# The start of a residual block reordered, one more weight buffer in its expert stage, and filler products between

## The chip, the cores and the metric

The kernel runs on one core of a Trainium2 chip. Its time is the device time of one execution in microseconds, and the time before is the median of three runs. The five engines of the core are TensorE (PE in the profile), VectorE (DVE), ScalarE (ACT), GpSimd (POOL) and SyncE (SP). Each works through its own list of instructions in order and waits on semaphores for the others. Transfers are issued from the lists of SP and of ScalarE and are carried by the same DMA engines.

## The reference, cut to what matters

The block takes x of 256 tokens by 1024 channels, all in float32. The first half normalises x, projects it with `w_in` into ten parts, runs two token mixers on them, merges them by gates and adds the result to x. The second half routes each token to 4 of 32 experts.

```python
xn = rms_norm(h, norm_mix_w[l])
z = xn @ w_in[l]                     # rg_x, rg_y, q, k, v, z, b_raw (16), a_raw (16), two gates
...
beta = sigmoid(b_raw)
g = -exp(gdn_A_log[l]) * softplus(a_raw + gdn_dt_bias[l])
...
h = h + mix @ w_out[l]
hn = rms_norm(h, norm_ffn_w[l])
logits = hn @ router_w + router_b    # top 4 of 32, softmax over the four
gu = xb @ w_gu[e] + b_gu[e]          # each expert: 1024 -> 2048 -> 1024
hid = (up + 1.0) * (gate * sigmoid(1.702 * gate))
y = hid @ w_down[e] + b_down[e]      # weighted and added to h
return rms_norm(h, norm_final_w)
```

`rms_norm(x, w)` is x times the reciprocal root of its mean square per token, times w per channel.

## The kernel before

The kernel is written out by hand. Every engine's order is fixed in the source, and `Steps` objects number the points at which one engine may wait for another. Tokens lie in two tiles of 128.

*Start.* SP issues the two tiles of x, the constants `C` (identity, triangles, ones) and the key weights (lines 415 to 420). ScalarE issues `V` (norm weights in columns), `R`, `W_ba` and `W_r` (lines 1021 to 1024), then squares x and sums it per token (L1033). VectorE makes the mean square (L1280), GpSimd its power -1/2 (L1845), and VectorE scales x by it with tokens in partitions (L1288). TensorE transposes the result, 16 blocks of 128 by 128 (L564); VectorE takes them out of PSUM and multiplies the norm weights in (L1294), which gives `xnT` with channels in partitions. TensorE then makes b_raw and a_raw with 32 columns of `W_ba` (L576). It waits for `W_ba` and `W_r` together, on one semaphore. After that come the key projections, `keys`, whose products are in `pair` (L584). VectorE's softplus (L1303 to L1341) runs beside the first keys, and `cumulative` on TensorE (L613) needs it.

*Mixers and merge.* Projections and heads follow on TensorE, with weights loaded by SP into slots of `ring` as they come free. `heads` is a second buffer for what the heads need; `mixT` holds the merged mix.

*Router stage.* `out_run(n, f, a, b)` (L877) multiplies tile n of the mix with half f of `w_out`, over channel blocks a to b, four runs in all. VectorE adds the residual (`add_projection`, L1670) and weighs by the norm (`weigh`, L1676); TensorE transposes h (`turned`, L889), VectorE takes it out (`evacuate`, L1686), and TensorE makes the logits (`routed`, L895). VectorE picks the four experts (`choose`, L1693 to L1712), and small products with triangles give each token its place (L914, L937 to L939). `gather` (L925) packs expert 0's tokens into 64 rows in two halves, one per token tile; ScalarE copies them out (L1237), TensorE transposes them (L931), ScalarE copies again (L1239), and the first turn can start.

*Experts.* A `turn` handles one expert: 72 products for gate and up with its bias (L979; 4 per block of channels, each product in two passes), the next expert's gather, the last one's scatter (L955), transposes and 32 products down (L1004). Four turns make a round, and a loop runs the rounds. Each expert's weights come in six pieces of 2 MB: four for gate and up, two for down. A piece is loaded into one of eight homes, six in `ring` and two in `heads`; `HOMES` gives the order. Piece i goes to home i mod 8, and `fill_piece` (line 518, its issue at L527) waits until TensorE has used what lay there (`piece_used`). The first eight wait for what `released` names: the pieces i = 0 to 3 go where the merge's weights or the heads lay, 4 and 5 wait for the last merge products, 6 and 7 (homes 4 and 5) for the last run of output products (`out_used`). SP's list is in order, so a piece that waits holds up those behind it. ScalarE's list loads `row_ffn`, `b_down`, `b_gu` and `row_final` at the lines 1216 to 1234.

*End.* The last scatter, the final norm on ScalarE, VectorE and GpSimd, and two stores.

Of the kernel before, what the change touches and what calls it, by code (L numbers as in the profile page):

```python
# [16 lines left out]
ALU = mybir.AluOpType  # L17
# [3 lines left out]
P = 128  # L21
# [95 lines left out]
def build(nc, x, vec, row, con, w_rg, w_rgg, w_ba, w_gdn, w_gates, w_bg, w_br, w_out, ffn_rows,  # L117
          moe_gu, moe_down, b_gu, b_down, out):
    ctx = ExitStack()
    with ctx:  # L120
# [11 lines left out]
        mixT = sb("mixT", [P, KT, T])  # L132
# [8 lines left out]
        heads = sb("heads", [P, 4 * (3 + T) + 64 * P])  # L141
# [56 lines left out]
        half_pow = sb("half_pow", [P, 4])  # L198
        root = sb("root", [P, NT * QKH])
# [37 lines left out]

        x_loaded, con_loaded = [sem(f"x_loaded{n}") for n in range(NT)], sem("con_loaded")
# [6 lines left out]
        piece_loaded = [sem(f"piece_loaded{s}") for s in range(len(HOMES))]  # L245
        piece_used = [sem(f"piece_used{s}") for s in range(len(HOMES))]
# [6 lines left out]
        A_dve = Steps(sem("a_dve"), ["pow", "root", "ms0", "pad", "ms1", "xn0", "xn1", "ev0", "ev1", "ev2", "ev3"])  # L253
        A_pe = Steps(sem("a_pe"), ["tr0", "tr1", "tr2", "tr3"])
# [45 lines left out]
        O_pe = Steps(sem("o_pe"), ["out00", "out01", "out10", "tr0", "tr1", "tr2", "router0", "pos0", "tr3", "router1",  # L300
# [4 lines left out]
        O_dve = Steps(sem("o_dve"), ["Y0", "gp0", "h00", "hw00", "h01", "hw01", "ms0", "h10", "hw10", "ev0", "ev1", "ev2"]  # L305
# [40 lines left out]
        def piece(s):  # L346
            flat_ = ringf if s < NPIECE else heads
            o = (s if s < NPIECE else s - NPIECE) * PIECE
            return flat_[:, o:o + PIECE]
# [11 lines left out]

        xa, ta, ti, L, yraw = cqk, thq, thv, cv, zraw
# [15 lines left out]
        row_final = mixT[:, :, :].rearrange("p k t -> p (k t)")[:, 0:D]  # L378
# [5 lines left out]
        squared = [ogf[:, 3072 + 512 * f:3072 + 512 * (f + 1)] for f in range(2)]  # L384
        bgu = xnT[:, :, :].rearrange("p k t -> p (k t)")[0:2 * NE, 0:D]
# [24 lines left out]
        def _(sp):  # L410
# [6 lines left out]
            sp.dma_start(C[:, :], con).then_inc(con_loaded, 16)  # L417
# [1528 lines left out]
```

## Time and profile before

| | us |
|---|---|
| median of three runs (1445.77 to 1449.64) | 1447.4 |
| the profiled execution, its own time | 1447.81 |
| its span, first to last instruction | 1446.0 |
| TensorE busy in the span | 1381.5 |
| VectorE / ScalarE busy | 434.8 / 219.1 |
| mean granted TensorE clock | 0.993 of full |

The page lists the span's busy time by engine, the span in slices, the DMA queues, the chain of work that ended last, and the costliest groups of instructions by line. A line such as L979 is line 979 of the kernel; `out<-in` names the buffers. In the lists by engine, a name with q at its end (SPq, ACTq) is that engine's issuing of transfers. A product of float32 shows as two records, so x72 there is 36 products.

### The profile page before, as it was taken

Reading aid. Unit: us, or ns where it says so; the run is one execution under the profiler, and the core shown is the slowest. Engines: PE = TensorE matmul, PEld = TensorE weight load, DVE = VectorE, ACT = ScalarE, POOL = GpSimd, SP = SyncE. Lnnn points to the kernel's source line nnn. Section 1 sums busy time; section 2 is a strip of 40 time slices with the busy share of each in tenths; the row PEclk is TensorE's granted clock in tenths of the full one; section 3 lists DMA queues with packets and bytes.
Section 4 is the critical chain, followed back from the end, with each engine's and each line's share of the span. In section 5 each row is a group of like instructions: output and inputs, shape, how many; then the busy total and the mean of one; then the engine's idle time right before and its main releaser. Section 6 shows DMA issues by size and latency. Waiting matters only on the chain.

```text
span 1446.0 us, 17248 instructions
## 1 busy us (share of the span) xinstructions
PE 1381.5 (96%) x6790; PEld 730.2 (50%) x6790; DVE 434.8 (30%) x1057; ACT 219.1 (15%) x481; POOL 34.5 (2%) x35
## 2 busy tenths in 40 slices
PE   7999999999999999999999999999999999989996
PEld 6888888888888533333333333333333333323332
DVE  4678655441100231131131122112311131112213
ACT  1444222221000011011011011101110011001111
POOL 0000011010000000000000000000000000000000
PEclk9999999999999989999999999999999999999999
DMA  7462424232746479999999999999999999999995
GB/s 268 164 233 91 153 79 152 77 121 73 296 162 283 185 290 427 427 429 428 428 429 428 429 428 428 428 428 429 429 428 429 428 429 428 428 428 428 429 428 223
DMA packets 59137, 474.67 MB, mean 328 GB/s; under 512 B 19024, under 2 KB 23520, under 8 KB 29280
## 3 DMA queue, kind: packets, MB, share of 16 engines
q1 hardware_dynamic: 57008, 472.37, 79.1%
q10 hardware_dynamic: 2096, 1.84, 0.4%
q8 instruction: 22, 0.36, 0.1%
q14 instruction: 11, 0.09, 0.0%
HBM read 471.56 MB, written 2.64 MB: 328 GB/s over the span
## 4 chain that ended last, share of the span: by engine, by line
PE 69%; DMA 27%; DVE 2%; ACT 1%; issue 0%; POOLq 0%; SPq 0%; POOL 0%; DVEq 0%
PE PS L979 19%; DMA ring<-moe_gu 14%; PE PS L584 13%; DMA heads<-moe_gu 12%; PE PS L1004 10%; PE PS L694 4%; PE PS L729 3%; PE PS L955 3%; PE PS L925 3%; PE PS L684 2%; PE PS L877 2%; PE PS L931 2%; PE PS L707 1%; PE PS L642 1%; PE PS L781 1%; PE PS L767 0%
## 5 line engine op out<-in xcount | busy, mean ns | idle before, releaser
L979 PE MATMUL PS<-ring,cqk 128*64 128x512 f32 x1536 | 346.8, 596 | 31.5 <-DMA ring<-moe_gu 31.5
L979 PEld LDWEIGHTS PS<-ring,cqk 128*64 128x64 f32 x1536 | 105.4, 137 | 266.6 <-issue 200.9
L1812 DVE TENSOR_SCALAR og<-PS 128x512 f32<-128x512 f32 x32 | 22.1, 692 | 688.7 <-PE PS L979 688.7
L584 PE MATMUL PS<-xnT,ring 128*128 128x256 f32 x896 | 208.1, 384 | 0.0
L584 PEld LDWEIGHTS PS<-xnT,ring 128*128 128x128 f32 x896 | 167.5, 192 | 22.0
L1004 PE MATMUL PS<-ring,cv 128*64 128x512 f32 x768 | 170.1, 595 | 0.0
L979 PE MATMUL PS<-heads,cqk 128*64 128x512 f32 x512 | 116.7, 600 | 10.0 <-DMA heads<-moe_gu 9.7
L1004 PEld LDWEIGHTS PS<-ring,cv 128*64 128x64 f32 x768 | 53.1, 137 | 101.2 <-issue 95.9
L1248 ACT ACTIVATE thv<-og 128x512 f32<-128x512 f32 x32 | 20.2, 630 | 533.4 <-DVE og L1812 533.4
L1798 DVE TENSOR_TENSOR h<-h,PS 128x512 f32<-128x512 f32 x132 | 81.9, 682 | 8.1 <-PE PS L955 8.1
L979 PEld LDWEIGHTS PS<-heads,cqk 128*64 128x64 f32 x512 | 35.4, 138 | 88.6 <-issue 68.7
L955 PE MATMUL PS<-og 64*128 64x512 f32 x264 | 65.6, 615 | 0.8 <-ACT og L1259 0.8
L925 PE MATMUL PS<-rgo,og 128*64 128x512 f32 x264 | 64.3, 607 | 0.0
L729 PE MATMUL PS<-ring,xnT 128*128 128x256 f32 x256 | 58.9, 379 | 0.0
L694 PE MATMUL PS<-og,ring 128*128 128x256 f32 x256 | 56.7, 379 | 0.8 <-ACT og L1197 0.8
L1004 PE MATMUL PS<-heads,cv 128*64 128x512 f32 x256 | 56.7, 595 | 0.5
L694 PEld LDWEIGHTS PS<-og,ring 128*128 128x128 f32 x256 | 48.6, 190 | 7.6 <-ACT og L1197 1.0
L1259 ACT ACTIVATE og<-PS 128x512 f32<-128x512 f32 x32 | 19.1, 597 | 206.2 <-PE PS L1004 206.2
L729 PEld LDWEIGHTS PS<-ring,xnT 128*128 128x128 f32 x256 | 47.0, 190 | 5.5
L955 PEld LDWEIGHTS PS<-og 64*128 64x128 f32 x264 | 22.7, 186 | 43.2 <-DVE og L1813 26.0
L925 PEld LDWEIGHTS PS<-rgo,og 128*64 128x64 f32 x264 | 19.0, 139 | 36.7 <-issue 36.5
L1004 PEld LDWEIGHTS PS<-heads,cv 128*64 128x64 f32 x256 | 18.3, 137 | 33.7 <-issue 33.7
(246 smaller groups left out, 1138.7 us busy)
## 6 DMA issues: line engine op xcount, KB each, us to landing
ring<-moe_gu SPq DMA_DIRECT2D x96, 2048.0 KB, 31.7
ring<-moe_down SPq DMA_DIRECT2D x48, 2048.0 KB, 35.3
heads<-moe_gu SPq DMA_DIRECT2D x32, 2048.0 KB, 31.4
heads<-moe_down SPq DMA_DIRECT2D x16, 2048.0 KB, 35.3
ring<-w_gdn SPq DMA_DIRECT2D x20, 1024.0 KB, 6.7
ring<-w_rg SPq DMA_DIRECT2D x8, 1024.0 KB, 9.6
ring<-w_gates SPq DMA_DIRECT2D x8, 1024.0 KB, 5.0
ring<-w_bg SPq DMA_DIRECT2D x8, 1024.0 KB, 5.1
```

Source lines behind the costliest of these rows:

```text
L584: ins = mm(PS[:, bank_, t * T:(t + 1) * T], ring4[:, slot, t, k, :], xnT[:, k, :], start=(k == 0), stop=(k == KT - 1))
L684: ins = mm(PS[:, M_BANKS[p][1], 0:T], ring16[:, s, k, :], rgo[:, k, :], start=(k == 0), stop=(k == KT - 1))
L694: ins = mm(PS[:, M_BANKS[p][2], 0:T], ring16[:, s, k, :], og[:, k, :], start=(k == 0), stop=(k == VH - 1))
L729: ins = mm(PS[:, PJZ, n * T:(n + 1) * T], xnT[:, k, n * P:(n + 1) * P], ring4[:, S_Z[g % 2], :, k, :], start=(k == 0), stop=(k == KT - 1))
L877: ins = mm(PS[:, 4 + 2 * n + f, :], mixT[:, k, n * P:(n + 1) * P], ring2[:, S_OUT[k // 2], k % 2, f * 512:(f + 1) * 512], start=(k == 0), ...
L925: ins = mm(PS[half * CAP:(half + 1) * CAP, XG, :], Ssel[:, n, :], hn[:, n, half * 512:(half + 1) * 512], start=(n == 0), stop=(n == NT - 1))
L931: ins = tr(PS[:, bank_, b * P:(b + 1) * P], src.rearrange("p (c b) -> p b c", b=4)[:, b, :], ident)
L955: ins = mm(PS[:, SC + 2 * n + half, :], ST[half * CAP:(half + 1) * CAP, n, :], Y[half * CAP:(half + 1) * CAP, :], start=True, stop=True)
L979: ins = mm(PS[half * CAP:(half + 1) * CAP, bank_, :], lhsT, rhs, start=(k == 0), stop=(k == KT - 1))
L1004: ins = mm(PS[half * CAP:(half + 1) * CAP, DN, :], hidT[:, f % 4, f // 4, :], piece(s)[:, (f % 4) * D + half * 512:(f % 4) * D + (half + 1 ...
L1798: v.tensor_tensor(hh, hh, bank(4 + i), ALU.add).then_inc(*S.ends(f"y{i}", r))
L1812: v.tensor_scalar(eg_, bank(0), LIMIT, None, ALU.min).then_inc(*S.ends("g", it))
```

## The change

The start is reordered. ScalarE loads the identity columns of `C` ahead of everything else on its list, and SP loads the rest of `C`. TensorE transposes x itself as each tile lands. VectorE takes the blocks out and multiplies the norm weights in (`turn_out`), giving `xraw`, not yet normed. It then puts the norm of each token on a diagonal (`diagonal`), and a product with ones spreads that to all partitions (`spread_norm`); one VectorE product per tile makes `xnT` from it. b_raw and a_raw are made from `xraw`, tile by tile (`project_ba`), and the norm is applied to them afterwards as a factor per partition: on ScalarE inside two tanh calls, on VectorE inside two additions. Seven products without use stand at TensorE's start (`keep_busy_early`).

The expert weights get a ninth home. `heads` and `mixT` become one buffer, `late`, of three pieces' size. The ninth home holds piece 8 of round 0 and is then not used again; from piece 9 on the eight homes go round as before, shifted by one. Round 0 is written out ahead of the loop on TensorE, ScalarE and VectorE.

In the router stage the output products of tile 1 are put in another order, evictions 0 and 1 come ahead of tile 1's residual, and products without use (`keep_busy`) stand at six places. `b_gu` is loaded earlier, and `b_gu`, `row_final` and the scratch for squares move to other buffers.

```diff
-        mixT = sb("mixT", [P, KT, T])
...
-        heads = sb("heads", [P, 4 * (3 + T) + 64 * P])
+        late = sb("late", [P, 3 * PIECE])
+        o_mix = 4 * (3 + T) + 64 * P
+        heads = late[:, 0:o_mix]
+        mixT = late[:, o_mix:o_mix + KT * T].rearrange("p (k t) -> p k t", k=KT)
...
-        def turn_of(i):
-
-            return i // len(HOMES)
-
-        def home(i):
-
-            return HOMES[i % len(HOMES)]
+        EXTRA = len(HOMES)
+
+        def spot(i, r):
+
+            if isinstance(r, int) and r == 0:
+                if i == EXTRA:
+                    return EXTRA, 0
+                i -= i > EXTRA
+                return HOMES[i % len(HOMES)], i // len(HOMES)
+            return HOMES[(i - 1) % len(HOMES)], LAPS * r + (i - 1) // len(HOMES)
...
+        xraw = rgo
+        TURN = (0, 1, 2, 5)
+        spread = cqk[:, :, 0:P]
...
-        row_final = mixT[:, :, :].rearrange("p k t -> p (k t)")[:, 0:D]
+        row_final = xnT[:, KT // 2:KT, :].rearrange("p k t -> p (k t)")
...
-        squared = [ogf[:, 3072 + 512 * f:3072 + 512 * (f + 1)] for f in range(2)]
-        bgu = xnT[:, :, :].rearrange("p k t -> p (k t)")[0:2 * NE, 0:D]
+        squared = [b_[:, :, :].rearrange("p a n -> p (a n)") for b_ in (cqk, cv)]
+        bgu = ogf[0:2 * NE, 3072:3072 + D]
...
-            sp.dma_start(C[:, :], con).then_inc(con_loaded, 16)
+            sp.dma_start(C[:, P:NCON], con[:, P:NCON]).then_inc(con_loaded, 16)
...
-                s, e, k = home(i), (ROUND * r + i // NPIECE) % NE, i % NPIECE
-                if i >= len(HOMES):
-                    sp.wait_ge(piece_used[s], LAPS * r + turn_of(i))
+                (s, lap), e, k = spot(i, r), (ROUND * r + i // NPIECE) % NE, i % NPIECE
+                if i > EXTRA:
+                    sp.wait_ge(piece_used[s], lap)
...
-                        2: (mix_used[0][1], mix_used[1][1]), 4: out_used[0:2], 5: out_used[2:4], 6: (), 7: ()}
-            for i, s in enumerate(HOMES):
+                        2: (mix_used[0][1], mix_used[1][1]), 4: out_used[0:2], 5: out_used[2:4], 6: (), 7: (),
+                        EXTRA: out_used[2:4]}
+            for i, s in enumerate((*HOMES, EXTRA)):
                 for s_ in released[s]:
-                    sp.wait_ge(s_, 1 if s in (4, 5) else KT // 2)
+                    sp.wait_ge(s_, 1 if s in (4, 5, EXTRA) else KT // 2)
                 fill_piece(i, 0)
             n = ROUND * NPIECE
-            for i in range(len(HOMES), n):
+            for i in range(EXTRA + 1, n):
...
+            def keep_busy_early(count):
+
+                for _ in range(count):
+                    mm(PS[:, 7, 0:P], wf[:, 0:P], wf[:, P:2 * P], start=True, stop=True)
+
+            def transposes(n):
 
                 for b in (2 * n, 2 * n + 1):
                     for i in range(4):
                         k = 4 * (b % 2) + i
-                        ins = tr(PS[:, b, i * P:(i + 1) * P], src[:, n, k * P:(k + 1) * P], ident)
-                    ins.then_inc(*steps.ends(f"tr{b}"))
-
+                        ins = tr(PS[:, TURN[b], i * P:(i + 1) * P], h[:, n, k * P:(k + 1) * P], ident)
+                    ins.then_inc(*A_pe.ends(f"tr{b}"))
+
+            def spread_norm(n):
+
+                pe.wait_ge(*A_dve.past(f"D{n}"))
+                mm(PS[:, 4 + 2 * n, 0:P], ones, spread[:, n, :], start=True, stop=True)\
+                    .then_inc(*A_pe.ends(f"rb{n}"))
+
+            def project_ba(n):
+                pe.wait_ge(*A_dve.past(f"ev{2 * n + 1}"))
+                for k in range(KT):
+                    ins = mm(PS[:, 3, n * 32:n * 32 + 32], xraw[:, k, n * P:(n + 1) * P], W_ba[:, k, :],
+                             start=(k == 0), stop=(k == KT - 1))
+                return ins
+
+            pe.wait_ge(idle_ready, 1)
+            keep_busy_early(7)
+            pe.wait_ge(ident_loaded, 16)
+            for n in range(NT):
+                pe.wait_ge(x_loaded[n], 16)
+                transposes(n)
             pe.wait_ge(con_loaded, 16)
-            for n in range(NT):
-                pe.wait_ge(*A_dve.past(f"xn{n}"))
-                transposes(hn, A_pe, n)
-
-            pe.wait_ge(*A_dve.past("ev3"))
+            spread_norm(0)
             pe.wait_ge(ba_loaded, 32)
-            for n in range(NT):
-                for k in range(KT):
-                    ins = mm(PS[:, 3, n * 32:n * 32 + 32], xnT[:, k, n * P:(n + 1) * P], W_ba[:, k, :],
-                             start=(k == 0), stop=(k == KT - 1))
-            ins.then_inc(*B_pe.ends("ba"))
+            project_ba(0)
+            spread_norm(1)
+            project_ba(1).then_inc(*B_pe.ends("ba"))
+            pe.wait_ge(*A_dve.past("xn1"))
...
+            def keep_busy(count):
+
+                for _ in range(count):
+                    mm(PS[:, 6, 0:P], ident, ones, start=True, stop=True)
...
-            out_run(1, 0)
-            out_run(1, 1, 0, 1)
+            out_run(1, 0, 0, 4)
             turned(0)
             turned(1)
-            out_run(1, 1, 1, 3)
+            out_run(1, 1, 0, 4)
+            out_run(1, 0, 4, 8)
+            routed(0, 0, KT)
             turned(2)
-            out_run(1, 1, 3, 5)
-            routed(0, 0, KT)
-            out_run(1, 1, 5, 7)
+            out_run(1, 1, 4, 6)
             routed(1, 0, 4)
-            out_run(1, 1, 7, 8)
+            out_run(1, 1, 6, 8)
             pe.wait_ge(*O_dve.past("sel0"))
             mm(PS[:, 0, 0:NE], tri_strict, sel_[:, 0, :], start=True, stop=True).then_inc(*O_pe.ends("pos0"))
             mm(PS[:, 1, 0:NE], ones, sel_[:, 0, :], start=True, stop=False)
+            keep_busy(1)
             turned(3)
+            keep_busy(3)
             routed(1, 4, KT)
...
             gather((0,))
+            keep_busy(4)
             pe.wait_ge(*O_dve.past("sel1"))
             mm(PS[:, 1, 0:NE], tri_strict, sel_[:, 1, :], start=False, stop=True).then_inc(*O_pe.ends("pos1"))
             mm(PS[:, 0, NE:2 * NE], ones, sel_[:, 0, :], start=True, stop=False)
             mm(PS[:, 0, NE:2 * NE], ones, sel_[:, 1, :], start=False, stop=True).then_inc(*O_pe.ends("counts"))
+            keep_busy(1)
             pe.wait_ge(*E_dve0.past("S1"))
             gather((1,)).then_inc(*E_pe0.ends("gather"))
+            keep_busy(3)
             pe.wait_ge(*E_act0.past("xg"))
             tiles_turned(DN, xgs, E_pe0, "trX", 0)
+            keep_busy(1)
             pe.wait_ge(*O_dve.past("gate1"))
...
+            act.dma_start(C[:, 0:P], con[:, 0:P]).then_inc(ident_loaded, 16)
...
             act.wait_ge(*B_pe.past("ba"))
-            A(tb.rearrange("p (n e) -> p n e", n=NT), PS[:, 3, 0:64].rearrange("p (n e) -> p n e", n=NT)[:, :, 0:VH],
-              ACT.Tanh, scale=0.5).then_inc(*B_act.ends("tanh_b"))
+            act.wait_ge(*A_dve.past("hr"))
+            for n in range(NT):
+                ins = A(tb[:, n * VH:(n + 1) * VH], PS[:, 3, n * 32:n * 32 + VH], ACT.Tanh, scale=hr[:, n:n + 1])
+            ins.then_inc(*B_act.ends("tanh_b"))
...
+            for t in range(2):
+                act.dma_start(bgu[t * NE:(t + 1) * NE, :], b_gu[:, t * D:(t + 1) * D]).then_inc(bgu_loaded, 16)
...
+            v.memset(wf, 0.0).then_inc(idle_ready, 1)
...
+            def turn_out(b):
+
+                n, k0 = b // 2, 4 * (b % 2)
+                dve.wait_ge(*A_pe.past(f"tr{b}"))
+                v.tensor_tensor(xraw[:, k0:k0 + 4, n * P:(n + 1) * P], bank3(TURN[b], 4), last(V[:, k0:k0 + 4], P), ALU.mult)\
+                    .then_inc(*A_dve.ends(f"ev{b}"))
+
+            def diagonal(n):
+                dve.wait_ge(*A_pool.past(f"rstd{n}"))
+                v.tensor_scalar(spread[:, n, :], ident, ss[:, 1, n:n + 1], None, ALU.mult).then_inc(*A_dve.ends(f"D{n}"))
+
             mean_square(0, A_act, A_dve)
             v.memset(rawp[:, :, 0:3], 0.0).then_inc(*A_dve.ends("pad"))
+            dve.wait_ge(vec_loaded, 16)
+            turn_out(0)
+            turn_out(1)
+            dve.wait_ge(ident_loaded, 16)
+            diagonal(0)
             mean_square(1, A_act, A_dve)
+            turn_out(2)
+            turn_out(3)
+            diagonal(1)
+            v.tensor_scalar(hr[:, :], ss[:, 1, 0:NT], 0.5, None, ALU.mult).then_inc(*A_dve.ends("hr"))
             for n in range(NT):
-                dve.wait_ge(*A_pool.past(f"rstd{n}"))
-                v.tensor_scalar(hn[:, n, :], h[:, n, :], ss[:, 1, n:n + 1], None, ALU.mult)\
+                tile_n = slice(n * P, (n + 1) * P)
+                dve.wait_ge(*A_pe.past(f"rb{n}"))
+                dve.wait_ge(*A_dve.past(f"ev{2 * n + 1}"))
+                v.tensor_tensor(xnT[:, :, tile_n], xraw[:, :, tile_n], mid(PS[:, 4 + 2 * n, 0:P], KT), ALU.mult)\
                     .then_inc(*A_dve.ends(f"xn{n}"))
...
-            add_projection(1, 0)
-            weigh(1, 0)
             dve.wait_ge(nf_loaded, 16)
             evacuate(0)
             evacuate(1)
+            add_projection(1, 0)
+            weigh(1, 0)
...
-            with dve.Fori(0, n_rounds) as r:
+            for p in range(ROUND):
+                turn(0, p)
+            with dve.Fori(1, n_rounds) as r:
```

## Rows read from the trace of the kernel before

**Rows 1.** Page, part 4: the chain that ended last, share of the span by engine.
```profile
PE 69%; DMA 27%; DVE 2%; ACT 1%; issue 0%; POOLq 0%; SPq 0%; POOL 0%; DVEq 0%
```
**Rows 2.** Windows of 10 us, 50 to 450: sums (length; then busy us by engine), means.
```profile
sum 400.00, PE 398.62 PEld 351.74 DVE 183.68 ACT 99.68 POOL 29.18; mean PE 9.97 PEld 8.79 DVE 4.59 ACT 2.49 POOL 0.73
```
**Rows 3.** Windows: stretch, length, busy us (count) by engine, granted clock, DMA share, GB/s.
```profile
516.00:518.00 2.00, 1.65 (x8) 1.25 (x10) 0.68 (x5) 0.87 (x2) 0.00 (x0) 0.50 0.00 0
...
522.00:524.00 2.00, 2.00 (x12) 0.67 (x10) 0.00 (x0) 0.00 (x0) 0.00 (x0) 1.00 0.00 0
...
524.00:526.00 2.00, 2.00 (x12) 0.63 (x10) 0.00 (x0) 0.00 (x0) 0.00 (x0) 1.00 0.70 164
...
1000.00:1100.00 100.00, 92.24 (x436) 30.76 (x434) 20.10 (x44) 9.78 (x19) 0.00 (x0) 1.00 1.01 429
...
1426.00:1428.00 2.00, 2.00 (x15) 1.20 (x16) 2.00 (x7) 1.36 (x3) 0.00 (x0) 1.00 0.18 74
```
**Rows 4.** Timeline of SP's queue: start, us until the last issue ends, line, transfer, count.
```profile
475.11 0.80 SPq L527 DMA_DIRECT2D ring<-moe_down  x2
...
500.46 6.44 SPq L527 DMA_DIRECT2D ring<-moe_gu  x2
...
523.69 3.76 SPq L527 DMA_DIRECT2D heads<-moe_gu  x2
...
542.64 11.80 SPq L527 DMA_DIRECT2D ring<-moe_gu  x4
...
569.64 11.80 SPq L527 DMA_DIRECT2D ring<-moe_gu  x4
```
**Rows 5.** The chain in order of time, router stage and first turns: start, us, what.
```profile
511.88 0.64 PE PS L937 x2
...
513.36 1.93 PE PS L925 x4
...
515.97 1.14 PE PS L931 x4
...
517.87 16.07 PE PS L979 x72
...
560.94 1.72 PE PS L925 x8
...
564.57 1.16 PE PS L931 x8
...
573.03 14.90 PE PS L979 x72
```
**Rows 6.** The chain in order of time, 0 to 60 us.
```profile
1.20 4.97 DMA h<-x
...
8.33 2.81 PE PS L564 x12
...
11.16 1.30 DVE xnT L1294 x2
...
12.51 5.10 PE PS L576 x32
...
17.61 8.96 PE PS L584 x32
...
34.15 0.89 PE PS L601 x8
...
35.83 7.01 PE PS L584 x32
```
**Rows 7.** DMA issues: transfer, queue, count, KB each, median us from issue to landing.
```profile
W_ba<-w_ba ACTq DMA_DIRECT2D x1, 128.0 KB, 6.4
...
W_r<-w_ba ACTq DMA_DIRECT2D x1, 128.0 KB, 7.7
```
**Rows 8.** Timeline of ScalarE's queue, 0 to 20 us: the same two transfers' issues.
```profile
1.68 0.45 ACTq L1023 DMA_DIRECT2D W_ba<-w_ba  x1
2.17 0.48 ACTq L1024 DMA_DIRECT2D W_r<-w_ba  x1
```

More of the change, by code:

```diff
@@ L244, in build @@
         out_loaded, out_used = ([sem(f"out_{n}{i}") for i in range(4)] for n in ("loaded", "used"))
-        piece_loaded = [sem(f"piece_loaded{s}") for s in range(len(HOMES))]
-        piece_used = [sem(f"piece_used{s}") for s in range(len(HOMES))]
+        piece_loaded = [sem(f"piece_loaded{s}") for s in range(len(HOMES) + 1)]
+        piece_used = [sem(f"piece_used{s}") for s in range(len(HOMES) + 1)]
         row_ffn_loaded, row_final_loaded, nf_loaded = sem("row_ffn_loaded"), sem("row_final_loaded"), sem("nf_loaded")
@@ L557, in _ @@
             mm, tr = nc.tensor.matmul, nc.tensor.transpose
-            def transposes(src, steps, n):
+            def keep_busy_early(count):
+                for _ in range(count):
+                    mm(PS[:, 7, 0:P], wf[:, 0:P], wf[:, P:2 * P], start=True, stop=True)
+            def transposes(n):
                 for b in (2 * n, 2 * n + 1):
@@ L1008, in turn @@
                         ins.then_inc(piece_used[s], 1)
-            with pe.Fori(0, n_rounds) as r:
+            for p in range(ROUND):
+                turn(0, p)
+            with pe.Fori(1, n_rounds) as r:
                 for p in range(ROUND):
@@ L1231, in _ @@
                 A(exs[:, n, :], logits[:, n, :], ACT.Exp, bias=negm[:, n:n + 1]).then_inc(*O_act.ends(f"exp{n}"))
-            for t in range(2):
-                act.dma_start(bgu[t * NE:(t + 1) * NE, :], b_gu[:, t * D:(t + 1) * D]).then_inc(bgu_loaded, 16)
             act.dma_start(row_final, ffn_rows[:, 1, :]).then_inc(row_final_loaded, 16)
@@ L1256, in turn @@
                 A(flat(ST), PS[:, 0, 0:T], ACT.Copy).then_inc(*E_act.ends("ST", it))
-                down = p * NPIECE + 5
-                act.wait_ge(piece_used[home(down)], LAPS * r + turn_of(down) + 1)
+                s, lap = spot(p * NPIECE + 5, r)
+                act.wait_ge(piece_used[s], lap + 1)
                 A(Y, bank(3), ACT.Copy, scale=0.5).then_inc(*E_act.ends("Y", it))
-            with act.Fori(0, n_rounds) as r:
+            for p in range(ROUND):
+                turn(0, p)
+            with act.Fori(1, n_rounds) as r:
                 for p in range(ROUND):
@@ L1301, in _ @@
             dve.wait_ge(*B_act.past("tanh_b"))
-            zb = PS[:, 3, 0:64].rearrange("p (n e) -> p n e", n=NT)
-            v.tensor_tensor(spx[:, 0:32].rearrange("p (n e) -> p n e", n=NT), zb[:, :, VH:2 * VH],
-                            mid(R[:, 32:48], NT), ALU.add)\
-                .then_inc(*B.ends("in_ba"))
+            for n in range(NT):
+                ins = v.scalar_tensor_tensor(spx[:, n * VH:(n + 1) * VH], PS[:, 3, n * 32 + VH:n * 32 + 2 * VH],
+                                             ss[:, 1, n:n + 1], R[:, 32:48], ALU.mult, ALU.add)
+            ins.then_inc(*B.ends("in_ba"))
             o, w = VEC["lam"]
@@ L1808, in turn @@
                 select(S, (it + 1) % NE, it)
-                gate_up = p * NPIECE + 3
-                dve.wait_ge(piece_used[home(gate_up)], LAPS * r + turn_of(gate_up) + 1)
+                s, lap = spot(p * NPIECE + 3, r)
+                dve.wait_ge(piece_used[s], lap + 1)
                 v.tensor_scalar(eg_, bank(0), LIMIT, None, ALU.min).then_inc(*S.ends("g", it))
@@ L1821, in turn @@
                 select_weighted(S, (it + 1) % NE, it)
-            with dve.Fori(0, n_rounds) as r:
+            for p in range(ROUND):
+                turn(0, p)
+            with dve.Fori(1, n_rounds) as r:
                 for p in range(ROUND):
```

37 lines of the change are left out of this document (16 added, 21 removed).

## The prediction

> **What bounds the kernel now.** I read the chain that ended last first, then the windows by stretch, then SP's issues, then the chain in order of time at the two places that the change touches.
>
> The chain names two bounds, TensorE for 69% of the span and DMA for 27% [rows 1]. They hold in different stages. From 50 to 450 us TensorE is busy for 398.6 of 400 us [rows 2], so what reaches this stage earlier leaves it earlier by the same amount. In the expert stage the DMA engines are full: 429 GB/s in a stretch from its middle, with TensorE idle for 8 of 100 us [rows 3]. The last full stretch of DMA begins after a pause. In 516 to 518 and in 522 to 524 us nothing is moved; in 524 to 526 it is 164 GB/s, which at 429 is 0.76 us of flow, so it starts at 525.2; in 1426 to 1428 it is 74 GB/s, so it ends at 1426.3 [rows 3]. SP's issues tell what flows there. Each expert has six pieces of 2 MB, 192 in all. Six are issued by 475.9, the seventh and eighth in the row of two at 500.46, and the ninth, p8 when counted from 0, at 523.69, when the first home has been read [rows 4]. So 184 pieces flow in 1426.3 - 525.2 = 901.1 us, 4.897 us each. The end of the kernel is the start of that flow, plus 184 pieces, plus a tail that the change leaves alone. Issue to flow takes 525.2 - 523.7 = 1.5 us.
>
> What starts the flow is TensorE's first reading of a home, and that hangs on the router stage. From 510 to 520 us TensorE's granted clock is the lower level, 0.50 in 516 to 518, and 1.00 again by 522 [rows 3].
>
> **Part 1, the start.** Before: keys begin at 17.61 us, after transposes from 8.33 and the 32-column products of W_ba (5.10 us from 12.51) [rows 6]. Now transposes need only x and the identity. The second x tile is there at 6.17 [rows 6]; sixteen transposes at 2.81/12 = 0.23 us are through by about 8.6. VectorE's four evictions cost 1.30/2 = 0.65 us each [rows 6], begin when the first mean square is in, at about 6.4, and end with the small steps at about 9.9; the two new products over 1,024 columns cost twice that, 1.3 each by the same row.
>
> What is late next is W_ba with W_r: the first product waits for both. Before, they were no limit: W_ba was issued at 1.68 and landed 6.4 us later, W_r 2.17 and 7.7, so 8.1 and 9.9 [rows 7, 8]. The change puts one more transfer, the identity, at the head of the same queue. By the issue alone (0.48 us [rows 8]) W_r would land at 10.3; by the spacing of those two landings, 1.8 us for one transfer, at 11.7. I take 11.4, near the second, because the landings are spaced wider than the issues: the queue is limited by its transfers.
>
> The Trainium skill (DMA: Bandwidth & Descriptors, "Queues, rings and completion order") says that each DMA engine takes turns between the queues with work, one packet at a time. By it the identity costs ScalarE's queue a full turn of packets behind x and the keys, as the wide spacing shows, and the start would give 0.7; by the issue alone it would give 1.8.
>
> From 11.4: products of tile 0 at the old rate 2.55 us, the spread of the norm 0.45 (a 128-column product is 0.89/4 = 0.22 us at the higher clock level (eight records, two for each [rows 6]), double at the lower), tile 1 2.55: keys begin at 16.95, 0.7 earlier. The second normed tile, 1.3 us after the spread, is ready at 15.8 and hides behind tile 1's products. The first keys took 8.96 us, later ones 7.01 [rows 6]: the clock was low there. I give 0.3 for its rising sooner and take **1.0 us**. Bounds: a second such spacing in the landing, 17.61 - 18.7 = -1.1; or the higher level throughout, half of 5.10 and 6.9 for the keys, so 11.4 + 2.55 + 0.2 + 6.9 = 21.1 against 26.6, 5.5. The seven early products without use (3.1 us at the lower level) lie before x lands; without that cover they would push the transposes, but not W_r.
>
> **Part 2, the products without use in the router stage.** The reordering of the output products adds and takes nothing from their sum; the last output product, which frees the homes of p6 to p8, stays last. Three steps stand on the chain at the lower level: the ranks of tile 1 (0.64 us), the second half of the gather (1.93; at the higher level eight such take 1.72, so four 0.86), four transposes (1.14; eight take 1.16, so 0.58) [rows 5]. If the clock stays up they cost 0.32, 0.86 and 0.58: 1.95 us gained. The first turn then starts with its first piece faster: before, 517.87 to 523.69 = 5.82 us [rows 4, 5]. In turn 2, which starts at 573.03 [rows 5], the second piece is released at about 581.1 (the last of the four issues that end at 569.64 + 11.80 [rows 4]), so 8.07 us in; a piece is 16 of that turn's 72 records, 14.90 x 16/72 = 3.3 us, up to 3.5, so the first is released at 4.6: 1.2 us. Together **3.1 us**. The added products, 13 of 0.22 us, are hidden behind VectorE's eviction and choice and ScalarE's copies; if the clock falls all the same they cost double and three of their six gaps are too short. Bounds: 3.1, or a loss, worked out under the rivals.
>
> **Part 3, the ninth home.** p8 no longer waits for TensorE; it is issued just behind p7 and fills 4.9 us of the 9 us pause. With 3.1 us taken from the pause, 1 to 2 us stay idle, so there is room. The flow that waits for the first reading has 183 pieces: 4.9 us. But the home serves once. p9 to p16 wait for a piece nine places back, from p17 on again eight back, and p18 waits for p10, the first half of expert 1's down weights, which TensorE reaches late in its turn. Before, that same reading let p18 out at 569.64 [rows 4], 45.95 us after p8's issue, and the flow came to p18 only 10 x 4.897 = 48.97 us after it began. Now it would come there after nine pieces, 44.1 us; it must wait for 45.95. So **3.0 us** are kept and 1.9 given back in one stall. Bounds 3.0 and 4.9.
>
> The early load of b_gu takes 0.26 MB out of the pause, not out of the full stretch. The first round written out changes no step of a turn, and later turns have spare time on TensorE [rows 3]: nothing.
>
> **Sum.** 1.0 + 3.1 + 3.0 = 7.1 us. The profiled execution took 1447.81 us, of which its span is 1446.0; 1447.81 - 7.1 = 1440.7. It lies 0.4 above the median, so from 1447.4: **1440.3 us**.
>
> **Rivals.**
> *More than forecast.* The early products bring the clock up for the start (5.5), or p18's stall is not there (4.9). For it: products without a pause from 12.51 did bring the clock up within the first keys, which took 8.96 us and not twice 6.9 [rows 6]. Against: the wait for W_r leaves TensorE idle for nearly 3 us ahead of them, and the release that p18 waits for is in the rows. With both, 1447.4 - 5.5 - 3.1 - 4.9 = 1433.9; with the start alone 1435.8. Chance 0.22.
> *The clock falls all the same, so the change doesn't do what it says.* Products queued ahead then delay: four of 0.45 between the gather's halves end 1.7 us after the choice is there, three more behind the gather overrun ScalarE's copy by 0.65. The router part is -2.4, the sum 1.0 - 2.4 + 3.0 = 1.6: 1445.8. For it: the clock fell in the old stage with gaps under 1 us. Against: those gaps are what is filled. Chance 0.17.
> *Slower.* The same place, but the lower level holds until the first home is released. From the last eviction on, every product without use then runs doubled, the turn starts 3.6 us late, and its first piece takes 2 x 4.6 = 9.2 instead of 5.82, 3.4 more: -7.0. The sum is 1.0 - 7.0 + 3.0 = -3.0: 1450.4. It decides once the low stretch costs more than the 4.0 of the other two parts. Against: before, the clock rose within 2 us of the turn's start. Chance 0.06.
>
> **How the numbers follow.** The forecast has 0.55, its own range 1438 to 1442.5. About 0.3% (4.3 us, 1443.1) is what a measurement here tells from no change. Faster: 0.55 and 0.22, and a little of the second rival where the clock falls late: 0.78. Same: most of the second rival and half of the slow one: 0.18. Slower by more: 0.04, when the start's lower bound comes on top. Range 1435.0 to 1444.5: it takes in most of the first rival and the better half of the second.
>
> **What would show it.** Start: the wait ahead of W_ba's first product names its DMA, at 11 to 12 us, and keys begin near 17; at 14 the landing step is wrong. Router: granted clock 1.00 from 505 to 525, the gather's second half 0.9, first turn 3 to 4 us earlier than at 517.9. Ninth home: three issues close together near 505, a DMA pause of under 4 us before 522, and a dip of about 2 us some 44 us after the flow starts; no dip means the 4.9. The forecast is wrong if the full stretch of DMA does not start some 4 us earlier, or if it is interrupted for longer.

## The result, and the profile after

The changed kernel took 1445.1 us (median of 9 runs, 1444.48 to 1446.17). The kernel before, run on the same chip, took 1449.38 (9 runs, 1445.77 to 1450.06). The ratio is 0.9974 with an interval of 0.9965 to 0.9983, so the change gains 0.26%: less than the 0.3% that the prediction calls a difference. The profiled execution took 1445.1 us, its span 1443.3, that is 2.7 below the span before. The nine runs of before range over 4.3 us, and the profiled one (1447.81) is 1.6 below their median, so what follows explains the 2.7 us between the two profiles; the rest of the difference between the medians is shown by no trace.

The forecast was 1440.3 us, and the measured time lies 0.6 above the range. Two of the three parts came out nearly as worked out. The third, the start, cost 2.5 us where 1.0 was expected as a gain.

The chain of the kernel after, 0 to 29 us (start, us, what; a DMA's piece runs from issue to landing), answers to [rows 6]:

```profile
2.17 0.53 ACTq L1065
...
2.73 10.09 DMA W_r<-w_ba
...
12.86 3.62 PE PS L593 x16
16.49 0.59 PE PS L587 x2
17.07 3.25 PE PS L593 x16
20.33 8.75 PE PS L615 x32
```

The start now hangs on one transfer, `W_r`. It is issued fifth on ScalarE's list and lands at 12.82 us. Then the products of `W_ba` (L593) take 3.62 and 3.25 us, and the keys (L615) start at 20.33, not at 17.61 as before. The windows of the same stretch (length, busy us and count by engine, granted clock, DMA share, GB/s), the first figures of which are TensorE's, say why these products are slow:

```profile
10.00:12.00 2.00, 0.00 (x0) 0.00 (x0) 0.65 (x1) 0.00 (x0) 0.00 (x0) 0.52 1.01 357
12.00:14.00 2.00, 1.14 (x6) 1.14 (x6) 0.00 (x0) 0.00 (x0) 0.00 (x0) 0.50 1.04 403
...
22.00:24.00 2.00, 2.00 (x7) 1.62 (x6) 1.72 (x9) 0.00 (x0) 0.00 (x0) 0.56 1.06 424
```

TensorE does nothing from 10 to 12 us, the granted clock falls to the lower level in that wait, and it stays there until 22 us and beyond. The first 32 records of the keys end at 29.07 us, before at 26.57. The first output product, 450 us on, starts at 477.52 instead of 475.03, by the chains of before and after:

```profile
475.03 21.46 PE PS L877 x50
```

```profile
477.52 17.17 PE PS L913 x40
```

That is 2.49 us later, so the whole delay was carried through the stage in which TensorE is always busy [rows 2].

The chain of the kernel after in the router stage answers to [rows 5]:

```profile
514.33 0.31 PE PS L975 x2
...
515.39 1.03 PE PS L962 x4
...
517.28 0.59 PE PS L968 x4
...
518.75 15.12 PE PS L1019 x72
```

The ranks take 0.31 us (0.64 before), the second half of the gather 1.03 (1.93), the transposes 0.59 (1.14), and the first turn 15.12 (16.07). The first turn starts 41.23 us after the first output product, before 42.84. The expert stage shows in SP's timeline and in the windows:

```profile
499.07 10.26 SPq L538 DMA_DIRECT2D ring<-moe_gu  x2
509.43 14.51 SPq L538 DMA_DIRECT2D late<-moe_gu  x2
...
569.55 0.33 SPq L538 DMA_DIRECT2D late<-moe_gu  x1
```

```profile
516.00:518.00 2.00, 2.00 (x15) 1.63 (x14) 1.82 (x10) 0.69 (x2) 0.00 (x0) 1.00 0.95 408
...
522.00:524.00 2.00, 2.00 (x12) 0.72 (x10) 0.00 (x0) 0.00 (x0) 0.00 (x0) 1.00 0.03 8
524.00:526.00 2.00, 2.00 (x12) 0.60 (x10) 0.00 (x0) 0.00 (x0) 0.00 (x0) 1.00 0.80 213
...
568.00:570.00 2.00, 2.00 (x12) 0.72 (x10) 0.00 (x0) 0.00 (x0) 0.00 (x0) 1.00 0.55 229
570.00:572.00 2.00, 2.00 (x12) 0.65 (x10) 0.00 (x0) 0.00 (x0) 0.00 (x0) 1.00 0.76 205
...
1422.00:1424.00 2.00, 2.00 (x15) 1.24 (x12) 2.00 (x5) 0.30 (x1) 0.00 (x0) 1.00 0.67 287
1424.00:1426.00 2.00, 2.00 (x12) 0.76 (x12) 1.40 (x6) 1.07 (x3) 0.00 (x0) 1.00 0.04 16
```

Where the DMA engines did nothing from 516 to 518 before [rows 3], they now move 408 GB/s. The row of two issues that begins at 509.43 holds p8, the piece of the ninth home, and p9, which waits for the first reading of a home; p9's issue of 0.33 us ends with the row, so it begins at 509.43 + 14.51 - 0.33 = 523.61. That is 46.09 us after the first output product. Before, the same release came at 523.69 - 475.03 = 48.66, so the router stage and the first piece gained 2.57. At 568 to 572 the flow dips, and p18 is issued at 569.55: the stall that the prediction describes. The flow ends at 1422 + 2 x (287 + 16)/429 = 1423.4 us, 2.9 earlier than before (1426.3).

The release itself is only 0.1 earlier (523.61, not 523.69 [rows 4]), because the start took back what the router stage gave; the other 2.8 are the ninth home's. Of the parts, -2.49 + 2.57 + 2.8 makes a gain of 2.9, and the span is shorter by 2.7.

### The profile page after: what moved, and what is told of

It is laid out like the page before. It is cut to its first block, busy times and chain, and to the rows that moved or that the text cites. A ratio compares the mean times of both kernels' runs of the same rounds, so it can differ in the third digit from the quotient of the medians.

```text
span 1443.3 us, 17262 instructions
## 1 busy us (share of the span) xinstructions
PE 1385.4 (96%) x6834; PEld 736.1 (51%) x6834; DVE 436.3 (30%) x1062; ACT 219.4 (15%) x482; POOL 34.1 (2%) x35
## 4 chain that ended last, share of the span: by engine, by line
PE 70%; DMA 27%; DVE 2%; ACT 1%; issue 0%; ACTq 0%; POOLq 0%; SPq 0%; POOL 0%; DVEq 0%
PE PS L1019 19%; DMA ring<-moe_gu 14%; PE PS L615 13%; DMA late<-moe_gu 12%; PE PS L1043 10%; PE PS L725 4%; PE PS L760 3%; PE PS L996 3%; PE PS L962 3%; PE PS L715 2%; PE PS L913 2%; PE PS L968 2%; PE PS L738 1%; PE PS L673 1%; DMA W_r<-w_ba 1%; PE PS L812 1%
## 5 line engine op out<-in xcount | busy, mean ns | idle before, releaser
L615 PE MATMUL PS<-xnT,ring 128*128 128x256 f32 x896 | 207.9, 384 | 0.0
L615 PEld LDWEIGHTS PS<-xnT,ring 128*128 128x128 f32 x896 | 167.3, 192 | 21.9
L1019 PE MATMUL PS<-late,cqk 128*64 128x512 f32 x528 | 120.8, 596 | 10.1 <-DMA late<-moe_gu 9.7
L1019 PEld LDWEIGHTS PS<-late,cqk 128*64 128x64 f32 x528 | 36.2, 137 | 90.3 <-issue 70.4
L1043 PE MATMUL PS<-late,cv 128*64 128x512 f32 x256 | 58.1, 595 | 0.0
L1043 PEld LDWEIGHTS PS<-late,cv 128*64 128x64 f32 x256 | 17.7, 137 | 33.8 <-issue 32.0
```

The costliest lines, as they stand in the source:

```text
L615: ins = mm(PS[:, bank_, t * T:(t + 1) * T], ring4[:, slot, t, k, :], xnT[:, k, :], start=(k == 0), stop=(k == KT - 1))
L1019: ins = mm(PS[half * CAP:(half + 1) * CAP, bank_, :], lhsT, rhs, start=(k == 0), stop=(k == KT - 1))
L1043: ins = mm(PS[half * CAP:(half + 1) * CAP, DN, :], hidT[:, f % 4, f // 4, :], piece(s)[:, (f % 4) * D + half * 512:(f % 4) * D + (half + 1 ...
```

## The experiments

Theory: the start's loss comes from the landing of `W_r`, and behind it from the clock that falls while TensorE waits. Rivals: the new steps of the start themselves cost the time, or the other two parts are worth less than read. Each kernel is the changed one with the edit shown; ratios are to the kernel before, run on the same chip. Where the start is not what is tested, its end (the end of the first keys, 26.57 before, 29.07 after) is told, since it shifts all that follows.

### The old start with the rest of the change

```diff
-            act.dma_start(C[:, 0:P], con[:, 0:P]).then_inc(ident_loaded, 16)
...
-            keep_busy_early(7)
...
-                transposes(n)
+                pe.wait_ge(*A_dve.past(f"xn{n}"))
+                transposes(hn, A_pe, n)
```

> The changed kernel with the start of the kernel before (constants in one load, norm ahead of the transposes, no early products); ninth home and router stage as changed. Both theories: the first keys begin at 17.6 us again and not at 20.3, the router stage and all after it 2.6 us earlier than in the changed kernel; span 1440.6 +-0.5, some 5.4 us under the kernel before. If the start did not cost the 2.6 us (the trace of one execution misleads), the time is that of the changed kernel, span 1443.3.

Measured: 1442.63 us, ratio 0.9959 (0.9945 to 0.9973), profiled span 1440.7, that is 2.6 below the kernel after. Keys start at 17.57 us, as before. The new start costs about what its chain says (2.5), and the two other parts are worth 1446.0 - 1440.7 = 5.3 us.

### W_r taken off the gate

The gate is the wait ahead of the first `W_ba` product, which asked for both transfers.

```diff
-            act.dma_start(W_r[:, :, :], w_ba[1]).then_inc(ba_loaded, 16)
+            act.dma_start(W_r[:, :, :], w_ba[1]).then_inc(wr_loaded, 16)
...
-            pe.wait_ge(ba_loaded, 32)
+            pe.wait_ge(ba_loaded, 16)
...
+            pe.wait_ge(wr_loaded, 16)
             out_run(0, 0)
```

> The changed kernel, but W_r has a semaphore of its own, waited for ahead of the output products; the order of the loads is unchanged. Theory 1 (the start waits for the landings on ScalarE's queue): the first product of W_ba starts when W_ba lands, at 11.1 us and not at 12.9, keys at 18.6, span 1441.6 (-1.7). Theory 2 (the new chain over VectorE's two wide products is what is late): keys stay at 20.3, span 1443.3.

Measured: 1442.87 us, ratio 0.9954 (0.9938 to 0.9971), profiled span 1442.3. Its chain:

```profile
2.16 8.71 DMA W_ba<-w_ba
...
10.91 3.62 PE PS L594 x16
...
15.12 3.25 PE PS L594 x16
18.37 9.82 PE PS L616 x32
```

The products start 1.95 us earlier and take as long as in the kernel after; the keys then take 9.82 instead of 8.75 and end 0.9 earlier. The clock had fallen already (0.58 in 10 to 12 us) and was still at 0.50 in 22 to 24, so more of the keys ran at the lower level. An earlier landing alone buys half of itself here.

### The wait filled

```diff
             spread_norm(0)
+            keep_busy_early(16)
             pe.wait_ge(ba_loaded, 32)
```

> The changed kernel with sixteen more products without use between the first spread of the norm and the wait for W_ba and W_r (8.6 to 12.9 us); the landings are as they were. Theory 1a (half of the loss is the clock that falls in that wait): granted clock 1.00 up to 20 us, the W_ba products 1.8 us for a tile and not 3.3 to 3.6, keys from 16.8 and 6.9 us long and not 8.75; span 1438.0 (-5.3). Theory 1b (only the landing counts, the products are slow for another reason): nothing, 1443.3. If the sixteen run at the lower level they last 7 us and the span is 1446.

Measured: 1442.91 us, ratio 0.9957 (0.9943 to 0.9971), profiled span 1439.2. Chain and windows:

```profile
12.63 1.97 PE PS L593 x16
...
14.90 2.03 PE PS L593 x16
16.93 8.34 PE PS L616 x32
```

```profile
14.00:16.00 2.00, 2.00 (x20) 2.00 (x20) 1.06 (x1) 0.00 (x0) 0.00 (x0) 1.00 1.05 390
16.00:18.00 2.00, 2.00 (x9) 1.82 (x9) 0.62 (x5) 0.44 (x2) 0.00 (x0) 0.53 1.04 383
...
20.00:22.00 2.00, 2.00 (x11) 1.77 (x10) 1.69 (x10) 0.00 (x0) 0.00 (x0) 1.00 1.02 404
```

`W_r` lands at 12.59 us, so the wait is nearly as long as in the kernel after, but with TensorE kept at work in it the same 34 records take 4.30 us instead of 7.46. The clock falls all the same, later, during the 32-column products, and is back by 20 us. The keys end at 25.27, 3.8 earlier than in the kernel after. Of that 0.2 are the landing and 3.6 the clock, which is more than the whole loss of 2.5: with nearly the same wait the keys now end 1.3 earlier than in the kernel before. The profiled run is the shortest of five, whose median is 1.9 us above it.

### W_ba third in the queue

```diff
             act.dma_start(V[:, :], vec).then_inc(vec_loaded, 16)
-            act.dma_start(R[:, :], row).then_inc(row_loaded, 16)
             act.dma_start(W_ba[:, :, :], w_ba[0]).then_inc(ba_loaded, 16)
+            act.dma_start(R[:, :], row).then_inc(row_loaded, 16)
```

and `W_r` on a semaphore of its own, as above.

> The changed kernel with W_ba loaded third on ScalarE's queue (identity, norm weights, W_ba, row constants, W_r) and W_r on a semaphore of its own. Theory 1 with the clock: W_ba lands near 8.9, TensorE waits less than 1 us, the clock stays at the higher level, keys at 12.8 to 13.0 and 6.9 us long: span 1434.2 to 1436. Landing without the clock: keys at 16.4, span 1439.4. Theory 2: VectorE's chain holds the keys at 20.3, 1443.3.

Measured: 1437.74 us, ratio 0.992 (0.9903 to 0.9936), profiled span 1435.5. The chain:

```profile
8.54 1.91 PE PS L594 x16
...
12.72 8.40 PE PS L616 x32
```

The products follow the spread of the norm at once, at the higher level, and the first keys end at 21.12 us: 5.45 earlier than before. That is the upper bound of the prediction's first part, 5.5, which the change could have had with two lines of ScalarE's list exchanged and one semaphore more.

### The identity on SP's list

```diff
-            act.dma_start(C[:, 0:P], con[:, 0:P]).then_inc(ident_loaded, 16)
...
                 sp.dma_start(h[:, n, :], x_v[n]).then_inc(x_loaded[n], 16)
+                if n == 0:
+                    sp.dma_start(C[:, 0:P], con[:, 0:P]).then_inc(ident_loaded, 16)
```

> The changed kernel with the identity issued by SP, between the two tiles of x, instead of at the head of ScalarE's list; the rest of the start as changed, W_ba and W_r again on one semaphore. Theory (the identity at the head is what delays that queue): ScalarE's issues and landings are those of the kernel before, W_ba near 8.1 and W_r near 9.9 us instead of 11.1 and 12.8, so the products of W_ba start near 10 instead of 12.86. If the granted level has fallen by then (3.6, 0.6, 3.3 us) the keys start at 17.4 and the span is 1440.4 to 1441.2; if it is still the higher one (2.0, 0.3, 2.0), at 14.3, keys 8.4 long, and the span is 1437 to 1438. Rival (the spacing comes from the full queue of SP, which now starts earlier against a start that asks for more, and not from the identity): W_r lands at 11.8 or later, keys start after 19.2 and the span is 1442 to 1443.5.

Measured: 1439.11 us, ratio 0.9921 (0.9905 to 0.9938), profiled span 1437.3. The DMA issues of the kernel after, 0 to 14 us (transfer, queue, count, KB, us from issue to landing), and then the same rows here:

```profile
W_r<-w_ba ACTq DMA_DIRECT2D x1, 128.0 KB, 10.1
...
C<-con ACTq DMA_DIRECT2D x1, 64.0 KB, 4.1
R<-row ACTq DMA_DIRECT2D x1, 32.0 KB, 7.1
```

```profile
W_r<-w_ba ACTq DMA_DIRECT2D x1, 128.0 KB, 6.7
...
C<-con SPq DMA_DIRECT2D x1, 64.0 KB, 4.1
```

```profile
2.17 6.67 DMA W_r<-w_ba
...
8.88 1.97 PE PS L595 x16
...
13.66 9.53 PE PS L617 x32
```

The last fence is the chain. With 64 KB less at the head of ScalarE's queue, `W_r` lands at 8.84 instead of 12.82 us, although TensorE still waits for both transfers. That is 1.0 earlier than expected and than before (9.87), where ScalarE's list was the same. The edit changes SP's list too: the loads of the key weights begin at 2.60 us, not at 2.13. So of the 3.98 us between the two kernels 2.95 are what the change cost against before, and 1.0 comes with SP's list, in a way that these runs do not show. TensorE now hardly waits, and most of the products run at the higher level. The span is 6.0 below that of the kernel after. The rival, by which SP's queue sets the spacing whatever stands ahead on ScalarE's, had `W_r` at 11.8 or later and is refuted.

The Trainium skill (DMA: Bandwidth & Descriptors, "Queues, rings and completion order"), on which the prediction drew, says that each DMA engine takes turns between the queues with work, packet by packet. The trace agrees in the direction: on ScalarE's queue, beside SP's full one, `R` with its 32 KB lands 7.1 us after its issue in the kernel after, and 4.3 here, with one transfer less ahead of it. No run here shows the single packets; the sizes are measured.

### The products without use at TensorE's start

```diff
-            keep_busy_early(7)
```

> The changed kernel without its seven early products without use of the start (everything else as changed). Theory 1: in the changed kernel they decide nothing, because TensorE waits for W_r until 12.8 us in any case and the granted clock has fallen by then: keys still start near 20.3, span 1442.5 to 1444, W_ba products 3.6, 0.6 and 3.3. Theory 2 (they hold the clock, though for a few us only): without them the products of W_ba take 3.8 and 3.5 and the keys start 0.3 to 0.5 later, span 1443.6 to 1444.3. Rival (they start a count at the end of which the clock falls: the kernel before, without them, was granted 1.00 to 14 us while TensorE did nothing until 8.3): without them the clock is still 1.00 at 12.8, the W_ba products take about 2.0, 0.3 and 2.0, the keys start near 17.2 and the span is 1440 to 1441.

Measured: 1444.88 us, ratio 0.9975 (0.9965 to 0.9985), profiled span 1442.9: nothing, as theory 1 says. `W_r` lands at 12.56, the `W_ba` products take 3.62 and 3.25, keys start at 20.06. The view of the clock, though, shows 1.00 in every window from 0 to 26 us, where the products are as slow as at 0.50 in the kernel after. That leads to the section on the hardware below.

Then the same in a better kernel, with `W_ba` third and two pieces in the ninth home (below):

> W_ba third in ScalarE's queue and two homes used twice, without the seven early products. Theory 1 (the early products hold the clock for the products of W_ba): without them those take 3.6, 0.6 and 3.3 instead of 2.2, 0.6 and 3.3 (or 1.9, 0.3 and 2.0), so the keys start 1.5 to 3.2 us later and the span is 1436.5 to 1438.5. Rival (the clock is 1.00 until about 14 us without any product, as the kernel before shows): W_ba products 1.9, 0.3 and 2.0, keys start near 12.7 and end near 21.1 to 21.6, span 1433 to 1434.

Measured: 1436.6 us, ratio 0.9919 (0.9903 to 0.9936), profiled span 1433.5; the chain has

```profile
4.61 3.65 PE PS L582 x16
...
8.82 1.87 PE PS L594 x16
...
12.88 8.49 PE PS L615 x32
```

Theory 1 falls here. Without the early products the transposes of x are slower (3.65 us for 16; with them, in the kernel with `W_ba` third, 8 and 8 take 1.31 and 1.09), but the `W_ba` products behind them are at the higher level all the same. The rival gave the right times; its ground, a clock at the higher level from the start, does not stand, since the transposes ran at half the pace. The early products are worth nothing measurable in either kernel. In the changed one, what they speed up ends long before `W_r` lands. In the better one the slow transposes end at 8.26 us and are themselves the chain, yet the first `W_ba` product starts only 0.3 later (8.82, with them 8.54).

### The router stage without its products without use

```diff
-            keep_busy(1)
...
-            keep_busy(3)
...
-            keep_busy(4)
```

(all six lines of this kind).

> The changed kernel without the thirteen products without use in the router stage (the seven at the start stay). Theory 1 (they hold the clock): granted clock falls near 512 us, the second half of the gather takes 1.9 and not 1.03 us, the first home is released about 2.7 us later, and as the DMA stream hangs on that release the span grows by 2.5 to 2.8, to about 1446. Rival (the new order of the output products brought the 2.7, the products nothing): span 1443.3.

Measured: 1447.91 us (10 runs), ratio 0.9998 (0.9988 to 1.0007), profiled span 1444.4. Windows and chain:

```profile
512.00:514.00 2.00, 1.01 (x8) 0.74 (x6) 1.29 (x8) 0.32 (x1) 0.00 (x0) 0.98 1.02 434
514.00:516.00 2.00, 1.74 (x5) 0.29 (x4) 1.76 (x12) 0.00 (x0) 0.00 (x0) 0.50 1.08 461
```

```profile
514.29 2.00 PE PS L960 x4
...
518.97 15.98 PE PS L1013 x72
```

Without them the clock falls as before, and the gather's second half and the first turn have nearly their old lengths. The release of p9 comes at 524.69 us; this profile's first keys had ended 0.93 earlier than those of the kernel after (28.14), so like for like it is 524.69 + 0.93 - 523.61 = 2.0 us later. The medians, on different chips, differ by 2.8. The products do what they are for, and with them gone the whole change is worth nothing measurable in the medians.

### The ninth home alone, and used twice

The old start and no router products; the new order of the output products and the ninth home stay:

> The kernel before with the ninth home, the rounds written out and the new order of the router stage, but with the old start and no products without use at all. Theory 1 (a home that serves once gives 4.9 us and takes 1.9 back where p18 waits for p10): span 1446.0 - 3.0 = 1443.0, with a dip of DMA near 571 us. Rivals: the whole 4.9, 1441.1, no dip; or nothing, 1446.

Measured: 1446.56 us (10 runs), ratio 0.9987 (0.9977 to 0.9997), profiled span 1443.6, 2.4 below before. Its flow ends at 1423.6 us (1426.3 before), with keys that ended 0.2 later, so the ninth home and the new order are worth about 2.9 without the rest, though the clock is at 0.50 from 512 to 520 us. The flow dips at 568 to 572 (311 and 156 GB/s) here too.

This kernel and the one with the old start differ in the thirteen products alone, so the pair tests them a second time. The issues of p8 and p9, first with the products and then without:

```profile
506.91 14.52 SPq L537 DMA_DIRECT2D late<-moe_gu  x2
```

```profile
507.02 17.25 SPq L537 DMA_DIRECT2D late<-moe_gu  x2
```

p9 is released at 521.10 and at 523.94; the first output products start at 475.00 and 475.11, so the products bring 2.7 us. Without them the release comes 48.83 us after the first output product, in the kernel before 48.66: the new order alone brings nothing, and the 2.9 are p8's. The rounds written out and the earlier load of `b_gu` are in every kernel here and were not tried alone.

Then the changed kernel, whole, with p17 in the ninth home too, so that the others shift by two from there:

```diff
-                if i == EXTRA:
-                    return EXTRA, 0
-                i -= i > EXTRA
+                if i in (EXTRA, 2 * EXTRA + 1):
+                    return EXTRA, i // (EXTRA + 1)
+                i -= (i > EXTRA) + (i > 2 * EXTRA + 1)
...
-            return HOMES[(i - 1) % len(HOMES)], LAPS * r + (i - 1) // len(HOMES)
+            return HOMES[(i - 2) % len(HOMES)], LAPS * r + (i - 2) // len(HOMES)
```

> The changed kernel, but the ninth home holds p8 and then p17, so that p18 takes the home of p9 and not of p10 and the rotation is shifted by two from there. Theory 1: the dip at 568 to 572 us goes, the DMA stream ends 1.9 us earlier, span 1441.4. Rival (the dip is no loss, or comes back at a later wait): 1443.3.

Measured: 1443.27 us, ratio 0.9965 (0.9951 to 0.9979), profiled span 1441.9. The windows where the stall was:

```profile
568.00:570.00 2.00, 2.00 (x12) 0.67 (x10) 0.10 (x1) 0.00 (x0) 0.00 (x0) 1.00 1.04 442
570.00:572.00 2.00, 2.00 (x12) 0.62 (x10) 0.00 (x0) 0.00 (x0) 0.00 (x0) 1.00 0.98 418
```

The dip is gone (229 and 205 GB/s in the kernel after). The flow ends at 1422 + 2 x 98/429 = 1422.5 us, 0.9 earlier, although the first keys had ended 0.67 later (29.74): 1.6 like for like (2.1 by the span), where the prediction has 1.9 for the stall.

### The version that beats both

`W_ba` third, `W_r` on its own semaphore, and the ninth home used twice:

> W_ba third on ScalarE's queue with W_r on its own semaphore, and the ninth home used twice: both edits together. Theory 1: they lie on one chain and add: 1435.5 - 1.9 = 1433.6 for the span. Rival: with the start earlier the DMA stream is no longer bound by the release that the second use takes away: 1435.5.

Measured: 1435.79 us (1433.43 to 1436.82), ratio 0.991 (0.9893 to 0.9927), profiled span 1435.0. Its clock fell sooner than in the kernel with `W_ba` third alone (`W_ba` products of 2.19 and 3.25 us, keys to 22.85), with the same code for the start. Like for like, with its keys ending 1.73 later than there, it is 2.2 us better (span 1435.0, not 1435.5); the version without early products, with keys 0.25 later, has 1433.5. So the two edits add, as far as one profile of each shows, and the rival is not borne out. It is the fastest version; the one of it without early products can't be told from it by time.

## Why the prediction was wrong, point by point

**The start: wrong in sign.** Two steps failed. The first is "I take 11.4, near the second, because the landings are spaced wider than the issues". The landings were spaced wider than the issues (1.75 us between `W_ba` and `W_r`, issued 0.56 apart), but the size was wrong: `W_r` landed at 12.82. I priced the identity by at most one spacing between two landings, 1.8 us, on top of the old landing at 9.9. From before to after `W_r` lost 2.95: with one more transfer at the head, those behind it were also spread, 4.8 us from the landing of `V` to that of `W_ba` and before 3.1. (One sum beside it has a slip: with `W_r` at 10.3, by the issue alone, the start would give 2.1 and not 1.8, which leaves out the 0.3 of the keys. Nothing rests on it.)

The second is "products of tile 0 at the old rate 2.55 us". The old 5.10 us for 32 records [rows 6] is not a rate but a mixture of both clock levels: in the kernel before, the records of 12 to 14 us were done at the higher level and those of 16 to 18 at the lower, as the rows in the last section show. The real lengths are 1.9 or 2.0 us for 16 records at the higher level and 3.3 to 3.6 at the lower. The wait made it the lower for all. I had put "the wait for W_r leaves TensorE idle for nearly 3 us" only against the rival in which the start gains more, and did not carry it into my own sum. From the first product to the keys it took 7.47 us, not 5.55.

Of the 3.4 us by which the keys missed their 16.95, 1.46 are the landing and 1.92 the products. The keys themselves were 0.2 faster (0.3 forecast). The lower bound of the part, -1.1, allowed for a second spacing but for no lower clock, and -2.5 lies outside. With the other parts as measured it brings the sum to the end of the range, 1447.4 - 2.9 = 1444.5. The last 0.6 are the 0.4 by which the profiled execution of before lay above the median that I started from, and the 0.2 between the parts and the span.

**VectorE's chain, evictions and spread.** They were not late: the first spread begins at 8.15 us, 4.7 before `W_r` lands, and the second normed tile (18.33) hid behind the products. This step was right.

**The router stage: right, size 2.57 of 3.1.** The three steps gained 0.33, 0.90 and 0.55, 1.78 together, and the turn's start 1.61 (1.95 forecast); the first piece of the first turn 0.96 (1.2 forecast). The granted clock is 1.00 in every window read from 494 to 526. The rivals "the clock falls all the same" and "slower" are both refuted, and the two kernels without these products show their ground: there it falls.

**The ninth home: right, 2.8 of 3.0.** p8 is issued behind p7, the pause shrinks to about 522 to 525 us, p18 is let out at 569.55, and the dip is there. That the stall takes the rest is shown by using the home twice.

**The sum.** 7.1 forecast, 2.9 by the parts: 3.5 short at the start, 0.5 in the router stage, 0.2 at the ninth home. The two parts that held make 5.4 us; with the old start they measured 5.3.

## What to carry to other kernels

A small transfer put at the head of a list is priced by how much later the last transfer that is waited for lands, which was more than one spacing here; and a gate on two transfers should wait only for the one it needs: two lines exchanged and one semaphore more were worth 7.8 us of span here, against 5.3 for the router stage and the ninth home together. Ahead of each wait that a change leaves on TensorE, ask what the clock will be behind it, and take durations from rows at one level, never from a group that spans both. A spare buffer in a ring buys a pause back only until the first piece that waits for the old distance; work out which piece that is, as its stall may be removed by giving the buffer a second use.

## What the runs showed of the hardware that was not expected

*The view of the granted clock shows 1.00 at the start whatever the pace is.* The windows of the kernel before, and then those of the changed kernel without early products:

```profile
12.00:14.00 2.00, 1.49 (x14) 1.49 (x14) 0.45 (x1) 0.00 (x0) 0.00 (x0) 1.00 1.04 404
...
16.00:18.00 2.00, 2.00 (x10) 1.91 (x10) 0.06 (x1) 0.20 (x1) 0.00 (x0) 0.50 1.05 385
```

```profile
14.00:16.00 2.00, 2.00 (x11) 2.00 (x11) 0.00 (x0) 0.00 (x0) 0.00 (x0) 1.00 1.05 390
```

In the first, 14 records of 32 columns in 1.49 us are 0.11 each at 1.00, and the slow ones at 0.50 about 0.2. In the second, 11 records fill the window under a 1.00; they take 3.62 us for 16 by the chain, exactly as in the kernel after, where the row shows 0.50. In the same way the first 16 transposes take 3.65 us without products ahead of them, and 2.4 with them, both under 1.00. So at the start, before the row shows a first change, the level is to be read from durations. I can't say from these runs when TensorE first reached the higher level in each.

*The clock can fall while TensorE is busy.* With the wait filled it fell at about 16 us, behind 32-column products without a gap (0.53 in 16 to 18). In the kernels with `W_ba` third, the same code for the start lost it at different moments: once near the end of the second set of products (0.51 in 12 to 14), once within the first (0.55 in 10 to 12). What decides between these executions stays open, and it is a difference of 1.7 us at the keys' end.
